# The last two conditioning groups with the conditioning columns stationary and the weights moving

## What was changed

A late group is now loaded by pairs of contraction tiles, all 512 columns at a time (four loads of 512 KB as before). A piece is two products with the nine conditioning columns stationary (128 x 9) and 512 weight columns moving; group 0 leaves nine rows on partitions 0 to 8 of bank 7, group 1 on partitions 32 to 40. TensorE does two pieces where it did one between the recurrent gates, so two pieces are left behind the last of the state's transposes instead of five. ScalarE copies the rows to SBUF (`stage`) between `roots(1)` and `ya(0)`, TensorE turns them back with eight products against the identity (`turn_late`, behind `gates(M_GTM)`), and VectorE waits for the turn instead of the last piece.

```diff
--- before.py
+++ after.py
@@ -127,7 +127,7 @@
         rr = shared([("tail_a", [P, J, NB * (KA - 1)], F32)],
                     [("gt_tok", [P, 2, KD, SMP], F32)])
         tail_a, gt_tok = rr["tail_a"], rr["gt_tok"]
-        rs = shared([("h_st", [9, WA], F32)], [("ada_late", [P, 4, KD, P], F32)],
+        rs = shared([("h_st", [9, WA], F32)], [("ada_late", [P, KD, GW], F32)],
                     [("w_hi", [P, 2, D], F32R), ("w_lo", [P, 2, D], F32R)])
         h_st, ada_late, w_hi, w_lo = (rs[n] for n in ("h_st", "ada_late", "w_hi", "w_lo"))
 
@@ -177,6 +177,7 @@
         ada_in = [sem("ada_in0"), sem("ada_in1")]
         late_in = [sem(f"late_in{i}") for i in range(4)]
         late_used, late_mod = sem("late_used"), sem("late_mod")
+        late_rows, late_turn = sem("late_rows"), sem("late_turn")
         staged_out = sem("staged_out")
         pool_set = sem("pool_set")
         pool_ord = sem("pool_ord")
@@ -316,8 +317,8 @@
             def load_late(a, i):
 
                 wait(sp, late_used, 4 * (a - 1) + (0, 2, 1, 3)[i] + 1)
-                at = (ADA0 + ADA_S + a) * GW + i * P
-                sp.dma_start(ada_late[:, i, :, :], wada_v[:, :, at:at + P]).then_inc(late_in[i], 16)
+                at, ks = (ADA0 + ADA_S + a) * GW, slice(2 * i, 2 * i + 2)
+                sp.dma_start(ada_late[:, ks, :], wada_v[:, ks, at:at + GW]).then_inc(late_in[i], 16)
 
             def load_out(k):
                 load_piece(W_OUT0 + k - 1, k % 2, w_out[0, k * P:(k + 1) * P, :], False)
@@ -898,6 +899,10 @@
             w_out_hi(6)
             w_out_hi(7)
             roots(1)
+            act.wait_ge(late_used, 4 * LATE)
+            for a in range(LATE):
+                at = slice(32 * a, 32 * a + 9)
+                act.activation(stage[at, 3, :], ps[at, 7, :], ACT.Copy).then_inc(late_rows, 1)
             ya(0)
             for j in range(J):
                 yb_hi(0, j)
@@ -1319,7 +1324,7 @@
             for j in range(J):
                 yb_lo(1, j)
 
-            dve.wait_ge(late_used, 4 * LATE)
+            dve.wait_ge(late_turn, LATE)
             b_late = par[:, C_BADA + ROW_L:C_BADA + 48].unsqueeze(2).broadcast_to([P, 48 - ROW_L, 9])
             dve.tensor_tensor(mod[:, ROW_L:48, :], ps[:, 7, 0:9 * (48 - ROW_L)].rearrange("p (r c) -> p r c", c=9),
                               b_late, ALU.add).then_inc(late_mod, 1)
@@ -1629,11 +1634,21 @@
 
                 a, i = q // 4, LATE_ORDER[q % 4]
                 pe.wait_ge(late_in[i], 16 * (a + 1))
-                at = 36 * a + 9 * i
-                for k in range(KD):
-                    last = mm(ps[:, 7, at:at + 9], ada_late[:, i, k, :], c_t[:, k, :],
+                for k in (2 * i, 2 * i + 1):
+                    last = mm(ps[32 * a:32 * a + 9, 7, :], c_t[:, k, :], ada_late[:, k, :],
                               start=(k == 0), stop=(k == KD - 1))
                 last.then_inc(late_used, 1)
+
+            def turn_late():
+
+                pe.wait_ge(late_rows, LATE)
+                for a in range(LATE):
+                    at = slice(32 * a, 32 * a + 9)
+                    wait(pe, late_turn, a)
+                    for i in range(4):
+                        last = mm(ps[:, 7, 36 * a + 9 * i:36 * a + 9 * i + 9], stage[at, 3, i * P:(i + 1) * P],
+                                  ident[at, at], start=True, stop=True)
+                    last.then_inc(late_turn, 1)
 
             pe.wait_ge(evac_a, 2 * J * NC)
             pe.wait_ge(evac_b, 2 * J * NC)
@@ -1643,16 +1658,19 @@
             turn_state(0, 6, KA - 1, lambda j: tail_p[:, j, :])
             recurrent_gates(1)
             late_piece(0)
+            late_piece(1)
             turn_state(1, 6, 4 * (KA - 1), lambda j: tail_a[:, j, 0:120])
             recurrent_gates(2)
-            late_piece(1)
+            late_piece(2)
+            late_piece(3)
             turn_state(2, 6, 4 * (KA - 1), lambda j: tail_a[:, j, 120:240])
             recurrent_gates(3)
             pe.wait_ge(tails, 2)
             turn_state(3, 6, KB - 1, lambda j: tail_bp[:, j, :])
-            late_piece(2)
+            late_piece(4)
+            late_piece(5)
             turn_state(4, 6, NB * (KB - 1), lambda j: tail_b[:, j, :])
-            for q in range(3, 4 * LATE):
+            for q in range(6, 4 * LATE):
                 late_piece(q)
 
             def gates(row0, bank_p, bank_s):
@@ -1673,6 +1691,7 @@
             pe.wait_ge(st_cp, 5)
             pe.wait_ge(tails, 3)
             gates(M_GTM, 4, 2)
+            turn_late()
 
             def tile_product(t, bank, n_k, act_k, ready, slots, middle=None):
```

## The program it belongs to

```python
sc = jax.nn.silu(c)                                   # 9 columns of 1024
mod = einsum('bd,de->be', sc, w_ada) + b_ada          # 9 x 6144
sh_m, sc_m, gt_m, sh_f, sc_f, gt_f = split(mod, 6)
h = rms_norm(x, g_mix) * (1 + sc_m) + sh_m
u = h @ w_in + b_in                                   # GLU value, GLU gate, recurrent, gelu gate
ya = silu(layer_norm(causal_dwconv(u_val * sigmoid(u_glu), width 31)))
yb = rg_lru(causal_dwconv(u_rec, width 4)) * gelu(u_y)
x = x + gt_m * (concat[ya, yb] @ w_out)
h2 = rms_norm(x, g_ffn) * (1 + sc_f) + sh_f
x = x + gt_f * (square(relu(h2 @ w_up)) @ w_down)
y = rms_norm(x, g_final)
```

## The kernel as it stood

| | |
|---|---|
| time, median of 3 runs (lowest, highest) | 1251.13 us (1250.1, 1251.24) |
| span of the profiled execution | 1251.5 us |
| PE / DVE / ACT / POOL busy, share of the span | 96% / 58% / 31% / 28% |
| chain that ended last: PE / issue / DVE / ACT / DMA | 76% / 11% / 8% / 2% / 2% |
| granted TensorE clock, slice 12 of 40 (344 to 375 us) | 0.6 of full |
| late pieces (L1634): first and last instruction start | 322.6 us, 359.2 us |
| first instruction of the output product (L1689) | 366.09 us |

### One profiled run, no edit

The page is one execution under the profiler, slowest core; times in us unless marked ns, Lnnn a source line. Parts: engine busy times, 40 slices in busy tenths (PEclk is TensorE's granted clock), DMA queues, the critical chain, the costliest instruction groups (busy, mean ns, idle before and its releaser), DMA issues.

```text
span 1251.5 us, 16252 instructions
## 1 busy us (share of the span) xinstructions
PE 1198.1 (96%) x6255; PEld 1075.9 (86%) x6255; DVE 728.7 (58%) x843; ACT 386.8 (31%) x682; POOL 347.3 (28%) x207
## 2 busy tenths in 40 slices
PE   6789999999799998999999999999999999999996
PEld 2589999978598888989989989989989989988985
DVE  2759999987996555435445445445445345345457
ACT  4742433423962434302302302302301301301322
POOL 0227888433631103202302301301301301301300
PEclk9799999989969998999999999999999999999998
DMA  9524334402515102201201201201201201201112
GB/s 299 178 68 118 102 115 122 118 17 68 168 37 177 35 1 67 68 1 35 85 18 34 84 17 34 84 17 34 84 17 34 84 17 34 84 17 34 50 46 97
DMA packets 80811, 87.36 MB, mean 70 GB/s; under 512 B 3816, under 2 KB 61440, under 8 KB 80771
## 3 DMA queue, kind: packets, MB, share of 16 engines
q1 hardware_dynamic: 78949, 85.82, 21.9%
q10 hardware_dynamic: 1822, 1.00, 0.3%
HBM read 81.72 MB, written 5.08 MB: 69 GB/s over the span
## 4 chain that ended last, share of the span: by engine, by line
PE 76%; issue 11%; DVE 8%; ACT 2%; DMA 2%; DVEq 1%; SPq 1%; ACTq 0%
PE ps L1689 11%; PE ps L1534 11%; PE ps L1536 11%; PE ps L1692 11%; PE ps L1690 11%; PE ps L1535 11%; DVE ps L1183 2%; DMA ada<-in_w_ada 2%; PE ps L1542 1%; PE ps L1634 1%; PE ps L1696 1%; PE ps L1695 1%; DVE tmp_a L1241 1%; PE ps L1446 0%; PE ps L1662 0%
## 5 line engine op out<-in xcount | busy, mean ns | idle before, releaser
L1534 PE MATMUL ps<-act_hi,w_hi 128*128 128x384 f32 (+1 forms) x1152 | 380.6, 330 | 8.8 <-POOL w_lo L411 4.6
L1536 PE MATMUL ps<-act_hi,w_lo 128*128 128x384 f32 (+1 forms) x1152 | 377.4, 328 | 0.0
L1535 PE MATMUL ps<-act_lo,w_hi 128*128 128x384 f32 (+1 forms) x1152 | 377.2, 327 | 0.0
L1534 PEld LDWEIGHTS ps<-act_hi,w_hi 128*128 128x128 f32 x1152 | 218.0, 189 | 12.0 <-issue 5.6
L1535 PEld LDWEIGHTS ps<-act_lo,w_hi 128*128 128x128 f32 x1152 | 217.8, 189 | 2.0 <-issue 0.3
L411 POOL TENSOR_TENSOR wb_lo<-raw,wb_hi 128x1024 fp32r<-128x1024 f32 x40 | 102.3, 2566 | 421.0 <-ACT wb_hi L613 415.0
L411 POOL TENSOR_TENSOR w_lo<-raw,w_hi 128x1024 fp32r<-128x1024 f32 x48 | 117.9, 2459 | 359.8 <-ACT w_hi L613 278.8
L1536 PEld LDWEIGHTS ps<-act_hi,w_lo 128*128 128x128 f32 x1152 | 217.6, 189 | 0.0
L1334 DVE TENSOR_TENSOR ps<-ps,gt_p 128x1024 f32<-128x1024 f32 x72 | 88.7, 1232 | 206.9 <-PE ps L1692 206.8
L1689 PE MATMUL ps<-wb_hi 128*128 128x512 f32 x512 | 199.4, 389 | 1.1 <-ACT gt_s L912 1.1
L1690 PE MATMUL ps<-wb_lo,wb_hi 128*128 128x512 f32 x512 | 199.2, 389 | 0.0
(11 more groups left out here) (231 smaller groups left out, 1302.1 us busy)
## 6 DMA issues: line engine op xcount, KB each, us to landing
raw<-in_w_up SPq DMA_DIRECT2D x32, 512.0 KB, 4.0
raw<-in_w_down SPq DMA_DIRECT2D x32, 512.0 KB, 3.3
raw_ada<-in_w_ada SPq DMA_DIRECT2D x24, 512.0 KB, 4.0
ada<-in_w_ada SPq DMA_DIRECT2D x8, 1024.0 KB, 14.9
x<-in_x_prompt SPq DMA_DIRECT2D x16, 512.0 KB, 8.1
raw<-in_w_in SPq DMA_DIRECT2D x16, 512.0 KB, 5.3
raw<-in_w_out SPq DMA_DIRECT2D x8, 512.0 KB, 3.3
ada_late<-in_w_ada SPq DMA_DIRECT2D x8, 512.0 KB, 4.6
```

Source lines behind the costliest of these rows:

```text
L1534: mm(out, wh, xh, start=(k == 0), stop=False)
L1535: mm(out, wh, xl, start=False, stop=False)
L1536: last = mm(out, wl, xh, start=False, stop=(k == KD - 1))
```

## Measured

Run time stayed within half a per cent, up by 0.31%.

The changed kernel took 1254.06 us (median of 9 executions, 1250.9 to 1256.38) against 1251.02 us before (9 executions, 1248.01 to 1251.83): 3.04 us more by the medians. The ratio of the runs is 1.0031 (3.9 us), with a 95% interval of 1.0021 to 1.0040 (2.6 to 5.0 us): slower by more than 0.2%.

What follows compares the result with a forecast made beforehand. VectorE's chain was taken to bound the kernel up to the output product, TensorE from there. From 1251.1 us, 0.1 us gained and 2.2 us lost to the clock gave 1253.2 us, range 1250.4 to 1254.6.

Steps and rivals of the forecast that it cites:

- TensorE's work there hides behind VectorE, to about 0.1 us: Ahead of the output product: TensorE is ready at 366.09 us, VectorE's last low part at 365.99, so earlier TensorE gains 0.1.
- the way to a faster kernel that the prediction saw: At the output product: VectorE's chain shifts against GpSimd's, the product starts 1 to 2 us earlier, clock up at once; 1249.8 us.
- The new form is hardly shorter: Late pieces: 32 products with nine columns stationary and 512 moving cost 14.1 us; the old 80 took 17.07 at half clock.
- TensorE ends some 8 to 12 us before VectorE: Ahead of the output product: TensorE ends pieces, gates and turn 8 to 12 us before 365.99 us, an estimate, gaining nothing.
- Some 4.5 us at half speed lose 2.2 us: Start of the output product: after a wait of 8 us or more it runs some 4.5 us at half clock, losing 2.2.

## Afterwards

### Why the prediction came out as it did

The time of 1254.06 us lies 0.9 us above the forecast of 1253.2 and within its range of 1250.4 to 1254.6, but the likeliest class was wrong: "within 0.2%" had 0.54 and "slower" 0.38, and the kernel became slower by 0.31% (0.21% to 0.40%). The mechanism was the one that was forecast. The step that failed is the size of the one cost in the sum, 2.2 us for the clock, against 3.04 us measured: the cold start of the output product is priced about right by it (1.96 us in the traces), and everything behind that start was put at nothing.

**The main cause of the loss.** TensorE gets ready for the output product some 12 us before VectorE has made its operands, its granted clock falls to 0.50 while it waits, and the product runs its first 4.2 us or so at half clock. This is shown from three sides. With the 11.77 us of waiting filled by 48 products whose results nobody reads, and all else of the change as it is, the kernel took 1250.57 us, a ratio of 1.0001 (0.9988 to 1.0013) to the kernel before. With the old products kept, and only moved ahead as the change does, it took 1253.86 us, 1.0027 (1.0015 to 1.0040). And with seven of the eight products of every late piece left out of the kernel before, so that TensorE has far less to do, it took 1253.54 us, 1.0015 (1.0003 to 1.0027): slower too.

**"TensorE's work there hides behind VectorE, to about 0.1 us"** was right. From the same ScalarE instruction ahead of the late pieces to the start of the output product it was 46.34 us before and after. With seven of the eight products of every late piece left out it was 364.34 - 318.01 = 46.33 us. So the way to a faster kernel that the prediction saw, a product that starts 1 to 2 us earlier, didn't come about. A chain of waits that runs over an engine (it led over 16.9 us of late pieces in the profile before) does not say that a second chain isn't just as long; here VectorE's ended at 365.99 us, 0.1 us before the product started.

**"The new form is hardly shorter"** was right: 14.1 us forecast, and 4 x 3.60 = 14.4 us in the trace, against 4 x 3.63 = 14.5 that the old form would take at the full clock. What made the old pieces long was the half clock, under which 80 instructions (five of the eight pieces) took 17.07 us. The prediction gave a wait of 4.11 us as the reason for that clock, which is only part of it: the clock did fall in that wait, at about 341.2 us, but then stayed at 0.50 through all the old pieces behind it with TensorE busy, and with the old pieces moved ahead it fell twice without a wait (at about 322.3 and 339.3 us). With the new form it stayed at 1.00 up to the wait ahead of the output product.

**"TensorE ends some 8 to 12 us before VectorE"** was right: 11.77 us of wait. ScalarE's two copies took 1.18 us and delayed nothing.

**"Some 4.5 us at half speed lose 2.2 us"**, the only cost in the sum, was right for the product's start and too small for the kernel, which lost 3.04 us by the medians (2.6 to 5.0 by the interval). From the product's start to the next long wait of TensorE the changed kernel took 118.93 us, the kernel with the old products moved ahead 119.11 and the one with most late products left out 118.83, against 116.97 before and 116.91 with the wait filled, so 1.9 to 2.1 us for a cold start. In the changed kernel the clock stood at 0.50 for 4.2 us of the product, half of which is 2.1 us, against 1.96 measured. The Trainium skill says in "TensorE: Matmul & The Clock Gate", under "Terms", that the penalty is about the throttled time times the share of the clock that is missing. The trace agrees.

The rest, at least 0.6 us by the interval and about 1 us by the medians, is not settled. It went away with the cold start when the wait was filled, as far as that kernel's interval of about 1.5 us either way can say. The extremes point the same way: the lowest times are 1248.01 and 1247.93 us before and 1248.09 with the wait filled, and 1250.87 to 1251.38 in the three kernels whose product starts cold. One place where it may lie is seen. TensorE waits 3.9 us in the MLP's first block in every trace, and the clock falls there too. With the wait ahead of the output product filled, it fell only 0.2 us after the work behind that MLP wait had begun and was low for 3.4 us. In the other four traces it had fallen before that work began, which then ran its first 4.7 to 5.0 us at 0.50. From there to the end of the span it is 767.8 us with the wait filled and 768.3 to 768.5 in the others. But one of these others is the trace of before, so this isn't shown to belong to the change; a single trace of each kernel can't part it from the scatter of some 5 us between executions.

**The class.** The bound of 0.2% is 2.5 us, and the forecast of +2.1 lay close under it, so a cost that was 0.4 us too small was enough for the wrong class. The sum priced the cold start from one place of the trace before, which came out well (the clock came back 4.1 to 4.7 us into the product in the three cold traces), and gave no term to any later stretch.

### What to carry to other kernels

Before an engine's work is shortened or moved ahead, look up which engine ends last at the next meeting: here TensorE and VectorE met within 0.1 us, so nothing could be won on TensorE alone. On TensorE an early end can even cost: the long wait that it opens lets the clock fall, and the dense work behind it pays at half speed. Judge such a move by the granted clock in the windows ahead of the next dense stage, and try filler products in the wait as a test: if the time comes back while the granted clock stays up, the loss was the clock's.

### What the runs showed of the hardware that was not expected

The clock fell twice without a wait. With the old products moved ahead, TensorE was busy in the records for all of 320 to 328 us and of 338 to 342 us, yet its granted clock went to 0.50 at about 322.3 us and again at about 339.3 us, each time behind two pieces (3.6 us) in which nine columns move over a 128 x 128 weight tile; behind the pair between these two it stayed at 1.00. In the changed kernel, whose pieces move 512 columns, it was 1.00 in every window of that stretch up to 354 us, with a wait of 1.91 us for a load in it. After TensorE's last instruction the clock fell at about 2.3 us in the changed kernel (351.70 to 354.0), at 3.6 us in the kernel before (337.54 to 341.2) and at 4.5 us with the old products moved ahead (351.92 to 356.4). So a wait of one and the same length, the 3.9 us in the MLP's first block, was followed by 3.4 us at 0.50 in one trace and by 4.7 to 5.0 us in the four others.
